# Gated projection and gates of a hybrid decoder layer as three products of high and low parts, with x kept in DRAM meanwhile

### What is the reference?

```python
h = rms_norm(x, g_mix)                      # 576 x 1024
a_glu, b_glu, q, k, v, qi, ki, wi, gc, ga = split(h @ w_in)
u = a_glu * sigmoid(b_glu)                  # 576 x 512 each
y = silu(layer_norm(causal_depthwise_conv31(u, w_dw) + b_dw))
conv_out = y @ w_cout
idx = top_k(indexer_scores(qi, wi, ki))     # 128 of 512 keys (prompt), 256 (sample)
att = gathered_attention(rope(q), rope(k), v, idx) @ w_aout
x = x + (sigmoid(gc) * conv_out + sigmoid(ga) * att) @ w_o
```

### What does the change do?

All 24 units of the gated projection and the gates become three products of high and low parts, from `w_raw`, `w_hi` and `w_lo`, two buffers each. The high part of the activations takes the space of `xT`, so `xT` is stored to DRAM and read back ahead of the output projection. ScalarE makes the high parts; GpSimd makes the low parts of the activations and of units 0 to 9 and 11, VectorE those of units 10 and 12 to 23. The last ten of the sixteen choosing rounds of block 3 go from ahead of the attention loop into its first steps, and the sample's convolution from steps 1 to 15 to steps 15 to 29.

```diff
+        (x_hi,), _ = place(used["xT"][0], [("x_hi", (P, KD, NT), F32R)])
+        x_dram = nc.dram_tensor("x_scratch", (P, KD, NT), F32, kind="Internal").ap()
-        UM = UA
+        UM = UA + 24
+        HI_AT = {3: 16, 5: 17, 9: 18, 11: 19, 15: 20, 17: 21, 21: 22, 25: 23}
...
 # SyncE
+                    if 4 * g + j == 6:
+                        sp.wait_ge(S_("iTp_ready"), 1)
+                        sp.wait_ge(S_("ping_free"), 17)
+                        sp.wait_ge(S_("pong_free"), 17)
+                    for k in {6: (0, 1, 2), 7: (3, 4, 5), 8: (6, 7)}.get(4 * g + j, ()):
+                        sp.dma_start(x_dram[:, k, :], xT[:, k, :]).then_inc(S_("x_moved"), 16)
-                native_load(m, win_v[:, 4 * (m % 2):4 * (m % 2) + 4, col:col + 256], 1024)
+                if m < NB + 2:
+                    sp.wait_ge(S_("ring_used"), N_RING + (11, 14)[m - NB])
+                load(UA + m - NB, win_v[:, 4 * (m % 2):4 * (m % 2) + 4, col:col + 256], m % 2, 1024)
...
+                for k in (2 * i, 2 * i + 1):
+                    sp.dma_start(xT[:, k, :], x_dram[:, k, :]).then_inc(S_("x_moved"), 16)
 # TensorE, mix_unit
-                for m in range(2):
-                    if m and between:
-                        between()
-                    for k in range(4):
-                        for hf_ in range(2):
-                            mm = pe.matmul(ps[:, 4 * half + 2 * m + hf_, 0:HALF], wt[:, k, m * P:(m + 1) * P],
-                                           h32[:, 4 * (n % 2) + k, hf_ * HALF:(hf_ + 1) * HALF])
+                unit(UA + n, n % 2, x_hi, h_lo, 4 * (n % 2), 4, half, n % 2 == 0, n % 2 == 1, between)
 # TensorE, gate_half
+                    for w, x, fst in ((hi, x_hi, True), (hi, h_lo, False), (lo, x_hi, False)):
+                        for hf_ in range(2):
+                            mm = pe.matmul(ps[:, 2 * m + hf_, 0:HALF], w[:, k, m * P:(m + 1) * P],
+                                           x[:, 4 * (n % 2) + k, hf_ * HALF:(hf_ + 1) * HALF])
 # VectorE
+            u_pair(1)
+            def gate_lo(n):
+                dve.wait_ge(S_("lo_ready"), UA + n + 2)
+                split_lo(UA + n, n % 2)
             choose(1, 7, 16)
+            gate_lo(10)
             choose(2, 0, 2)
-            u_pair(1)
             prompt_qk(1)
+            gate_lo(12)
-            choose(2, 2, 16)
-            choose(3, 0, 2)
+            choose(2, 2, 8)
+            gate_lo(13)
+            choose(2, 8, 16)
             own_heads(0)
-            choose(3, 2, 16)
+            gate_lo(14)
+            choose(3, 0, 6)
+            gate_lo(15)
...
 # VectorE, loop over the steps i
-                if 1 <= i < 16 and i % 2:
-                    conv_sample(i // 4, i // 2 % 2)
+                if 2 <= i < 22 and i % 2 == 0:
+                    choose(3, 5 + i // 2, 6 + i // 2)
+                if i - 1 in HI_AT:
+                    gate_lo(HI_AT[i - 1])
+                if 15 <= i < 31 and i % 2:
+                    conv_sample((i - 15) // 4, (i - 15) // 2 % 2)
 # GpSimd
+                if 52 <= sent[0] < 56:
+                    for k in range(2 * sent[0] - 104, 2 * sent[0] - 102):
+                        pool.wait_ge(S_("hhi_ready"), KD + 1 + k + 1)
+                        pool.tensor_tensor(h_lo[:, k, :], h32[:, k, :], x_hi[:, k, :].bitcast(F32), ALU.subtract)
...
+            lo(UA + 3)
+            lo(UA + 4)
+            gather_values(1)
+            lo(UA + 5)
+            gather_values(2)
+            lo(UA + 6)
```

More of the change, by code:

```diff
@@ L523, in _ @@
                     col = (COL_GC, COL_GA)[n // 8] + 256 * (n % 8 // 2)
-                native_load(m, win_v[:, 4 * (m % 2):4 * (m % 2) + 4, col:col + 256], 1024)
+                if m < NB + 2:
+                    sp.wait_ge(S_("ring_used"), N_RING + (11, 14)[m - NB])
+                load(UA + m - NB, win_v[:, 4 * (m % 2):4 * (m % 2) + 4, col:col + 256], m % 2, 1024)
+                while m < NB + 2 and sent[0] < (62, NS)[m - NB]:
+                    query_load(sent[0])
+                    sent[0] += 1
                 if m == 22:
@@ L527, in _ @@
                         sp.dma_start(stn[:, b, :], inp["state_conv"][0, 4 * b:4 * b + 4].rearrange("s t c -> (s t) c")).then_inc(S_("state_in"), 16)
-                if n == 10:
+                if n == 6:
                     sp.wait_ge(S_("qk_ready"), 3)
@@ L534, in _ @@
             va = inp["w_aout"].rearrange("o (k p) n -> p (o k) n", p=P)
-            sp.wait_ge(S_("ring_used"), N_RING + 35)
             load(UM, va[:, :, 0:256], 0, 1024)
-            sp.wait_ge(S_("ring_used"), N_RING + 38)
             load(UM + 1, va[:, :, 256:512], 1, 1024)
-            sp.wait_ge(S_("ring_used"), N_RING + NATIVE)
+            sp.wait_ge(S_("unit_used"), UM - 1 + 3)
             for i in range(4):
@@ L648, in rows_unit @@
                 for k in range(4):
-                    pe.wait_ge(S_("h_ready"), KD + kc0 + k + 1)
+                    pe.wait_ge(S_("h_ready"), 2 * KD + kc0 + k + 1)
                     for m in range(2):
@@ L663, in seventh @@
                 if i == 1:
-                    pe.wait_ge(S_("h_ready"), 2 * KD + j + 1)
+                    pe.wait_ge(S_("h_ready"), 3 * KD + j + 1)
                 if j == 0:
@@ L802, in _ @@
                 if t == 0:
-                    pe.wait_ge(S_("xp_in"), 64)
+                    pe.wait_ge(S_("x_moved"), 64)
                     for f in range(8):
@@ L1059, in mix_unit @@
             def mix_unit(n, between=None):
-                if n == 0:
-                    pe.wait_ge(S_("hf_ready"), 2 * KD)
+                if n < 2:
+                    pe.wait_ge(S_("h_ready"), KD + 4 * n + 4)
                 if n == 2:
@@ L1073, in mix_unit @@
                 half = 1 if n in (2, 3) else 0
-                pe.wait_ge(S_(f"ring{(NB + n) % RING}"), native_count(NB + n))
-                wt = wn[:, SLOT[(NB + n) % 6], :].rearrange("p (k n) -> p k n", k=4)
-                for m in range(2):
-                    if m and between:
-                        between()
-                    for k in range(4):
-                        for hf_ in range(2):
-                            mm = pe.matmul(ps[:, 4 * half + 2 * m + hf_, 0:HALF], wt[:, k, m * P:(m + 1) * P],
-                                           h32[:, 4 * (n % 2) + k, hf_ * HALF:(hf_ + 1) * HALF],
-                                           start=(n % 2 == 0 and k == 0), stop=(n % 2 == 1 and k == 3))
-                mm.then_inc(S_("ring_used"), 1)
+                unit(UA + n, n % 2, x_hi, h_lo, 4 * (n % 2), 4, half, n % 2 == 0, n % 2 == 1, between)
             def values(j):
@@ L1176, in _ @@
                     logits_turn()
-                if n == 6:
+                if n == 7:
                     probs_turn()
@@ L1193, in gate_half @@
                 if m == 0:
-                    pe.wait_ge(S_(f"ring{(NB + n) % RING}"), native_count(NB + n))
+                    pe.wait_ge(S_("lo_ready"), UA + n + 3)
                 if n % 2 == 0:
                     pe.wait_ge(S_("mix_free" if m else "sgb_ready"), n // 2 - 2)
-                wt = wn[:, SLOT[(NB + n) % 6], :].rearrange("p (k n) -> p k n", k=4)
+                hi = w_hi[:, n % 2, :].rearrange("p (k n) -> p k n", k=4)
+                lo = w_lo[:, n % 2, :].rearrange("p (k n) -> p k n", k=4)
                 for k in range(4):
[L1199 to L1202, removed]
+                    for w, x, fst in ((hi, x_hi, True), (hi, h_lo, False), (lo, x_hi, False)):
+                        for hf_ in range(2):
+                            mm = pe.matmul(ps[:, 2 * m + hf_, 0:HALF], w[:, k, m * P:(m + 1) * P],
+                                           x[:, 4 * (n % 2) + k, hf_ * HALF:(hf_ + 1) * HALF],
+                                           start=(n % 2 == 0 and k == 0 and fst), stop=(n % 2 == 1 and k == 3 and w is lo))
                 if m == 1:
-                    mm.then_inc(S_("ring_used"), 1)
+                    mm.then_inc(S_("unit_used"), 1)
                 elif n % 2 == 1:
@@ L1461, in _ @@
             for b in range(4):
-                act.dma_start(xnp[:, b, :], inp["x_prompt"][P * b:P * (b + 1)]).then_inc(S_("xp_in"), 16)
+                act.dma_start(xnp[:, b, :], inp["x_prompt"][P * b:P * (b + 1)]).then_inc(S_("x_moved"), 16)
             for f in range(8):
@@ L1578, in _ @@
                         relu(8 * j, 8 * j + 8)
+                        if j < 2:
+                            act.wait_ge(S_("x_moved"), 64 + 16 * KD)
+                            for k in range(4 * j, 4 * j + 4):
+                                act.wait_ge(S_("hf_ready"), KD + k + 1)
+                                act.activation(x_hi[:, k, :], h32[:, k, :], ACT.Copy).then_inc(S_("hhi_ready"), 1)
                     act.wait_ge(S_("pscore_used"), 24)
@@ L1581, in _ @@
                     act.wait_ge(S_("rcol_ready"), 1)
+                if g == 3:
+                    act.wait_ge(S_("ring_used"), N_RING + 12)
+                    hi(UA)
```

(56 more changed lines are left out.)

### What did one profiled run look like?

The page is one execution under the profiler, slowest core; times in us unless marked ns, Lnnn a source line. Parts: engine busy times, 40 slices in busy tenths (PEclk is TensorE's granted clock), DMA queues, the critical chain, the costliest instruction groups (busy, mean ns, idle before and its releaser), DMA issues. The chain is left out here.

```text
span 1568.4 us, 20798 instructions
## 1 busy us (share of the span) xinstructions
PE 1481.4 (94%) x8219; PEld 1147.0 (73%) x8219; DVE 1085.9 (69%) x1658; ACT 505.6 (32%) x773; POOL 591.1 (38%) x420
## 2 busy tenths in 40 slices
PE   5988999989999988989989999999999999999998
PEld 2333488767888866435766555679999999999998
DVE  1256299999994798989796777566679866564221
ACT  2333322111212222131222344463345544453211
POOL 2001265444337866657125776013111644520000
PEclk8998999999999999999999999999999999999999
DMA  9995154222225887959438876032422233212222
GB/s 348 378 380 177 56 82 104 94 74 87 81 81 190 281 293 253 332 160 354 126 90 285 276 243 210 29 137 94 135 67 84 78 108 95 85 65 75 77 87 93
DMA packets 156931, 248.75 MB, mean 159 GB/s; under 512 B 11966, under 2 KB 104910, under 8 KB 156572
## 3 DMA queue, kind: packets, MB, share of 16 engines
q1 hardware_dynamic: 131742, 164.22, 32.2%
q0 software_dynamic: 23104, 76.16, 15.3%
q10 hardware_dynamic: 1989, 7.07, 1.2%
HBM read 237.58 MB, written 10.20 MB: 158 GB/s over the span
## 5 line engine op out<-in xcount | busy, mean ns | idle before, releaser
L2654 POOL TENSOR_TENSOR w_lo<-w_raw,w_hi 128x1024 fp32r<-128x1024 f32 x65 | 164.7, 2533 | 289.7 <-ACT w_hi L1305 289.6
L688 PE MATMUL ps<-bh,wqr 128*128 128x288 f32 x936 | 205.3, 295 | 4.2 <-DVE wqr L1852 2.0
L1305 ACT ACTIVATE w_hi<-w_raw 128x1024 fp32r<-128x1024 f32 x88 | 91.5, 1040 | 315.6 <-PE ps L639 254.8
L2710 POOL DMA_INDIRECT kv<-cache_k,idxT x128 | 141.5, 1105 | 71.9 <-DVE kprod L2363 39.1
L2722 POOL DMA_INDIRECT kv<-cache_v,idxT x128 | 131.7, 1029 | 86.8 <-PE ps L1096 48.8
L688 PEld LDWEIGHTS ps<-bh,wqr 128*128 128x128 f32 x936 | 155.5, 188 | 5.0 <-DVE wqr L1852 3.8
L639 PE MATMUL ps<-h_hi,w_hi 128*128 128x512 f32 x352 | 139.5, 396 | 3.0 <-DVEq L2154 1.7
L639 PE MATMUL ps<-h_hi,w_lo 128*128 128x512 f32 x352 | 138.1, 392 | 0.0
L639 PE MATMUL ps<-h_lo,w_hi 128*128 128x512 f32 x352 | 138.0, 392 | 0.0
L704 PE MATMUL ps<-a_hi,wqr 128*128 128x288 f32 x704 | 122.3, 295 | 0.0
L1081 PE MATMUL ps<-h,wn 128*128 128x288 f32 x448 | 114.5, 415 | 5.2 <-DVE U_p L2195 3.7
(11 more groups left out here) (490 smaller groups left out, 3262.5 us busy)
## 6 DMA issues: line engine op xcount, KB each, us to landing
w_raw<-w_ffn_in SPq DMA_DIRECT2D x56, 512.0 KB, 3.7
wq<-w_ffn_in SPq DMA_DIRECT2D x40, 512.0 KB, 3.6
wn<-w_in SPq DMA_DIRECT2D x36, 512.0 KB, 6.5
qb<-q_scratch SPq DMA_DIRECT2D x64, 256.0 KB, 5.4
ring<-w_ffn_in SPq DMA_DIRECT2D x28, 512.0 KB, 8.9
w_raw<-w_ffn_out SPq DMA_DIRECT2D x24, 512.0 KB, 3.5
wq<-w_ffn_out SPq DMA_DIRECT2D x20, 512.0 KB, 3.4
ring<-w_ffn_out SPq DMA_DIRECT2D x14, 512.0 KB, 10.1
```

The lines of the kernel that those rows point to most:

```text
L688: mm = pe.matmul(ps[:, bank + m, 0:HALF], w[:, k, m * P:(m + 1) * P], b[:, j, k, :], start=(j in (0, 1, 5) and k == 0 and fst), stop=(k == ...
L1305: act.activation(w_hi[:, slot, 0:n], w_raw[:, slot, 0:n], ACT.Copy).then_inc(S_("hi_ready"), 1)
L2654: pool.tensor_tensor(w_lo[:, slot, 0:n], w_raw[:, slot, 0:n], w_hi[:, slot, 0:n].bitcast(F32), ALU.subtract)\
L2710: pool.indirect_dma_start(kv[:, n % KV, c, :], None, rows[0], bass.IndirectOffsetOnAxis(ap=idxT[:, c, n:n + 1], axis=0))\
```

### How fast was the old version?

| | us |
|---|---|
| median of 3 runs (lowest, highest) | 1574.33 (1571.73, 1579.39) |
| the profiled execution | 1570.36 |
| its span in the profile | 1568.4 |
| TensorE busy | 1481.4 (94%) |
| VectorE busy | 1085.9 (69%) |
| GpSimd busy | 591.1 (38%) |
| ScalarE busy | 505.6 (32%) |
| mean granted TensorE clock | 0.978 of full speed |

### What was predicted before the run?

The prediction took TensorE to bound both stretches, with VectorE becoming the bound in the attention loop: 1574 - 11 (loop) - 9 (ahead of it) = 1554 us, between 1531 and 1582.

### Did it help?

The edit cost 1.3% of the run time.

The changed kernel takes 1592.80 us (median of 8 runs, 1590.85 to 1596.07) against 1571.95 us of the kernel before beside it (8 runs, 1569.14 to 1579.39): the ratio is 1.0128 with a 95% interval of 1.0110 to 1.0146, so it is slower by 20 us. Its profiled execution took 1589.51 us with a span of 1587.7 us.

A forecast was written before the change was run, and what follows sets the result against it.

The forecast's parts named there:

- TensorE bounds both stretches: Gated projection with first gates, and attention loop: TensorE sets the time; shorter products save it 34 us together.
- VectorE becomes the bound only inside the loop: Attention loop: over 21 us of added VectorE work against 35 us idle, shrinking by 19, leaves about 11 us gain.
- The loop was to begin 9 us earlier: Ahead of the loop: short waits for weights through two buffers leave about 9 us of TensorE's 15 us saving.
- latency on the weights' path only: Ahead of the loop: 2.4 us on GpSimd for each low part, expected to cause only short waits.
- a unit falls from 7.5 to 6.4 us on TensorE: Each unit: 32 records at 0.235 us give way to 48 products at 0.133 us.
- 15 were foreseen: Gated projection and first gates: TensorE saves 14 x 1.1 = 15 us.
- 19 us were foreseen: Attention loop: TensorE saves 10 x 1.9 = 19 us.
- 34.8 us of idle time: Attention loop: VectorE's idle time behind TensorE's logits, to take ten choosing rounds and eight low parts, over 21 us.
- The loop was expected to save 11 us: Attention loop: about 11 us of TensorE's 19 us saving remains, with VectorE as the bound.
- storing and reading x lies off the path: Storing x and reading it back: no term in the sum.
- the weights' chain: Load, high part, low part, product late at 24 units: 58 us against 34 saved, about 1598 us; slower by over 0.5%: 0.19.

### Why was the prediction wrong?

The prediction was 1554 us, faster; the change takes 1592.8 us where the kernel before takes 1572.0.

The main cause is the new subtractions that GpSimd makes. With ScalarE writing scaled copies in place of all of GpSimd's low parts the kernel took 1569.5 us, 23.3 less; with the activations' eight alone replaced so, 1583.5, 9.3 less. (These copies do not hold the low parts; they measure time only.)

How the activations' eight cost this is shown. They make VectorE's operations with two input tensors longer at a time when VectorE is nearly as late as TensorE. Ahead of the gated projection VectorE works through the sample's key logits and the indexer's scores; the query norm, the gated values and the sample's logits follow on it. Beside runs of scores, six of the eight (8.3 us) lengthened VectorE's work by 9.4 us; beside key logits, where every second operation reads one tensor and kept its 1.222 us, the other two and three low parts of weights (11.0 us) lengthened it by 5.4. The norm began 17.0 us later. Eight GpSimd multiplications of about the same size added to the kernel before, and nothing else, made the norm 9.8 us late and cost 6.6 to 8.7 us.

The Trainium skill, "SBUF — State Buffer", section "SBUF: two separate sides", says that VectorE and GpSimd share a pair of ports that one instruction holds to its end, that a VectorE operation with two SBUF inputs needs it against a GpSimd operation that reads SBUF, and that the loser fully blocks. The trace agrees: 2.76 us of subtractions lengthened four operations from 3.40 to 6.67 us, and a reduction of one tensor stayed at 1.222 us.

How the eleven low parts of weights cost the other 14.0 us (12.4 by the ratios to the kernel before) is shown only in part. They too lengthen VectorE's operations (two of the query norm took 4.37 and 3.38 us instead of 2.29 and 1.22). But replacing them also shortened TensorE's waits for low parts, from 7.3 to 3.3 us, and gave GpSimd time for the gathers of the sample's values, for which TensorE waited 2.9 us before the change, 18.5 after it and 14.6 in that run. No run separates these three.

The second cause is that the sample's convolution, 19 us of VectorE, went into the second half of the attention loop, where VectorE was then busy for 88.6 of 101.1 us. Put back alone in the changed kernel, it gave 1584.4 us, 8.4 less by the medians and 6.1 by the ratios to the kernel before. In the kernel before, the new order of the convolution and the choosing rounds alone cost 4.8 us. TensorE's granted clock in that half rose from 0.90 to 0.96 with it; how much came through VectorE's lateness itself and how much through the clock is not separated. With both causes taken away the kernel took 1560.9 us, 9.7 less than the kernel before beside it (ratio 0.9945, 0.9926 to 0.9964), so the two explain 32 us between them (29 by the ratios) and the rest of the change is a gain.

Point by point:

- That TensorE bounds both stretches, so that its savings count and VectorE becomes the bound only inside the loop, was the step that failed. Ahead of the loop VectorE was 5.6 us behind being the bound: before the change its gated values were ready at 761.2 us and TensorE came to the sample's logits at 766.8; after it they were ready at 787.0 and TensorE had waited 4.7 us. The loop was to begin 9 us earlier and began 8.2 us later; with GpSimd's low parts off it, it began 11.8 us earlier. A window in which TensorE is busy throughout says nothing on how close the next engine is.
- GpSimd's low parts were priced as latency on the weights' path only (2.4 us each, mostly hidden). Much of their cost lay on VectorE. The eight low parts of the activations, which cost 9.3 us, were not in the sum at all.
- That a unit falls from 7.5 to 6.4 us on TensorE was right at full clock: 6.3 us, and ahead of the loop TensorE's busy time fell by 19.4 us where 15 were foreseen. In the loop the saving was mis-sized: 19 us were foreseen, and TensorE's busy time for the ten units fell by 10.3 us, from 88.4 to 78.1. The sum took the new products at full clock, and the loop ran at 0.89 to 0.90 (0.93 and 0.98 before).
- The extra work of VectorE in the loop was set against 34.8 us of idle time as one sum over the loop. The loop was expected to save 11 us and took 11.7 us more. Leaving the ten choosing rounds out returned only 3.1 us (in a kernel without GpSimd's low parts), while the 19 us of convolution, which add nothing to the loop's total and were therefore not counted, cost 6 to 8 us by being moved to the second half.
- That storing and reading x lies off the path was right as far as the rows show: VectorE waited 4.0 us for query loads sent behind the stores, but its scores began only 0.6 us later, and the stretch behind the loop took 0.6 us less than before.
- The way in which the kernel might be slower was to be the weights' chain, 24 times 2.4 us of low parts that TensorE waits for. TensorE did wait 11.5 us, for two low parts and not for every one, and behind the longer of these waits VectorE's query norm waited 4.8 us for its root from ScalarE. A kernel with unit 1's weights loaded earlier took 1591.4 us; it moved the wait to unit 2 instead of removing it (17.1 us in all). So the share of these waits stays open.

Open is also where the rest of TensorE's saving is in the kernel of 1560.9 us. Its loop of 169.5 us is still longer than the 166.0 before; TensorE waits 11.0 us for gathered values between 600 and 1100 us (2.9 before), and the granted clock of the loop's first half is 0.86 against 0.93. Neither was taken away by itself.

### What carries over to other kernels?

Before work is given to an idle GpSimd, look at what VectorE does at that moment. In this kernel, beside runs of VectorE's two-input operations, GpSimd's elementwise work was charged to VectorE in full (8.3 us cost 9.4), and about half beside a mix with one-input operations (11.0 us cost 5.4). Idle time of an engine is read from the stretch in which the work will run, not from the sum over a stage, and moved work is priced although the total stays the same. When the bounding engine is made faster, find first how many microseconds behind it the next engine is.

### What did the runs show of the hardware?

GpSimd is held by VectorE too. While VectorE multiplied two tensors for 2.29 us, an indirect DMA instruction of GpSimd that otherwise takes 0.95 us took 2.58; beside the same multiplication in the kernel before it took 2.57. The timelines of the changed kernel, VectorE and GpSimd:

```profile
828.84 2.29 DVE L2487 TENSOR_TENSOR kn<-kn,small 128x2048 f32<-128x2048 f32 x1
```

```profile
828.12 0.95 POOL L2767 DMA_INDIRECT kv<-cache_v,idxT  x1 [0.30 <-issue]
829.38 2.58 POOL L2767 DMA_INDIRECT kv<-cache_v,idxT  x1 [0.30 <-issue]
```

TensorE came back from a wait at half its rate. Behind 9.74 us of idle time the pairs of products began 0.48 us apart, at a granted clock of 0.50, and only from 759.37 us on 0.26 us apart, at a granted clock of 1.00, which is the step from the 1.2 GHz level to the 2.4 GHz level:

```profile
754.55 0.82 PE L608 MATMUL ps<-x_hi,w_hi 128*128 128x288 f32 x2 [9.74 <-POOL w_lo L2699]
755.17 0.68 PE L608 MATMUL ps<-h_lo,w_hi 128*128 128x288 f32 x2
755.65 0.68 PE L608 MATMUL ps<-x_hi,w_lo 128*128 128x288 f32 x2
...
759.37 0.43 PE L608 MATMUL ps<-h_lo,w_hi 128*128 128x288 f32 x2
759.63 0.42 PE L608 MATMUL ps<-x_hi,w_lo 128*128 128x288 f32 x2
```
